# Three row-form projections of a hybrid decoder step turned into column form, with transposes behind them

## The chip, the core and the metric

The kernel runs on one core of a Trainium2 chip. A core has TensorE (matrix products, written to PSUM, a memory of eight banks), VectorE, ScalarE and GpSimd for everything else, and queues that start transfers between the chip's HBM and SBUF, the working memory. The engines run at the same time and wait for each other by semaphores. The metric is device time in microseconds (us) of one execution; lower is better.

## The reference

One layer is computed for 288 tokens: 256 of a prompt and 32 of a sample group, D_MODEL is 2048, everything in float32.

```python
h = RMSNorm(x)
z = einsum('btd,dc->btc', h, w_in)   # a_u, a_v 2048 each, q 2048, six k/v of 512 each, 48, g_a, g_b 2048 each
k_c, k_s, k_w = rope(k_c), rope(k_s), rope(k_w)          # v_c, v_s, v_w as they are
v = layernorm(gelu(a_v));  A = gelu(a_u) * (causal_mix(v) + bias)
B = gated sum of compressed, selected and window attention
x = x + (sigmoid(g_a) * (A @ w_pa) + sigmoid(g_b) * (B @ w_pb)) @ w_o
x = x + experts(RMSNorm(x));  y = RMSNorm(x)
```

The change touches three of the products with 2048 input rows: the 3072 key/value columns of w_in, the 2048 columns of a_v, and w_o.

## The kernel before, in words

**Chunks.** Each large projection streams its weight matrix in chunks of 256 columns. The 2048 rows of a chunk come as 16 slices of 128 rows (index k), in two halves of eight slices; a half is one 1 MB transfer into one of four slots of `ring` (SyncE's queue, L441). A slot is loaded again once `w_used` says that TensorE is done with its last content. An iteration of a loop is two chunks, b = 0 (slots 0, 1) and b = 1 (slots 2, 3). The stages in order of time, with their chunks: key/value (12), the gates' small product and the compressed keys, q (8), attention, v (8), u (8), merge (32, w_pa, w_pb and the gates), w_o (8), and after them the experts.

**Precision.** TensorE multiplies in a rounded format (fp32r). To keep float32 accuracy each operand is split: ScalarE casts a slot to a rounded high part (L712, `round_slot`), VectorE subtracts it from the original for the rest (L1101, `rest_slot`, into `ring_lo`), and TensorE adds up three products: high*high, high*rest and rest*high. PE waits for `w_lo`, the count of rests, before each half.

**Two forms of a chunk.** `split_rows_chunk` (L1675, matmuls on L1689 to L1691) gives tokens as rows: for each k and each of three token tiles (128, 128 and 32 tokens) the tokens are the stationary operand, and 256 weight columns move through. A chunk is 16 x 3 x 3 = 144 matmuls of 256 columns. `split_cols_chunk` (L1694, matmuls on L1706 to L1708) gives output columns as rows: for each k and each of two blocks of 128 weight columns the weights are stationary, and all 288 tokens move. A chunk is 16 x 2 x 3 = 96 matmuls of 288 columns. Before the change key/value, v and w_o use the row form; q, u and merge use the column form.

**PSUM.** Chunk b of the row form fills banks 3b to 3b+2 with one token tile each; that of the column form fills banks 3b and 3b+1. Banks 6 and 7 serve transposes (`group`, L1640), and bank 6 also takes the product of the gates after the key/value stage (L1723).

**Who empties.** Key/value: ScalarE copies chunk 0 (L729, L730), VectorE chunk 1 (L1115, L1116), to `kv`, whose rows are tokens. v: ScalarE applies gelu (L863, L864) to `v_tok`. w_o: VectorE adds to x (L1437, L1438). PE waits for the emptying of a bank pair one iteration before it fills it again. Behind the key/value stage VectorE rotates the keys (L1132 to L1137) and raises `roped`, for which PE waits after the gates' product, before it transposes keys (L1647). Behind v, PE transposes the mixing weights in three groups (L1930, L1931; VectorE empties them at L1056), and then starts u. Behind w_o, ScalarE takes the sums of squares of x (L696) for the second norm.

**Order.** Every engine's order is written out by hand: the lines of an engine's block run in the order of the code, and `loop` writes the first iteration, a hardware loop for the others, and where asked the last.

Of the kernel before, what the change touches and what calls it, by code (L numbers as in the profile page):

```python
# [177 lines left out]
def build(nc, a, outs, cap_debug=None):  # L178
    (y_prompt, y_sample, o_kcp, o_vcp, o_ksp, o_vsp, o_kwp, o_vwp,
     o_kcs, o_vcs, o_kss, o_vss, o_kws, o_vws, o_vchunk) = outs  # L180
    with ExitStack() as ctx:
# [97 lines left out]
        hidcT = sb("hidcT", [P, 2, NSEQ * KVH * NCB])  # L279
        kcT = sb("kcT", [P, NSEQ * KVH * NCB])  # L280
# [91 lines left out]
        for n in ("x_in consts_in small_in_in w_aux_in w1_in wbr_in ln_in ws_in ptab_in "  # L372
# [36 lines left out]
        def hi_slots(n, out_turns):  # L409

            return out_hi if out_turns or (isinstance(n, int) and n >= 2 * M_IT) else ring_hi

# [270 lines left out]
        def _(act):  # L683
# [22 lines left out]
            act.dma_start(wbr, w_view[:, :, C_BR:C_BR + 48]).then_inc(s.wbr_in, 16)  # L706
# [33 lines left out]
            for t in range(3):  # L740
                r = ROWS[t]
                for c, src in enumerate((1, 2, 0)):
                    A(gbr[0:r, t, :, c], ps[0:r, 6, t * 48:(t + 1) * 48].rearrange("p (h c) -> p h c", c=3)[:, :, src], ACT.Sigmoid).then_inc(s.br_done, 1)
# [292 lines left out]
        def _(dve):  # L1036
# [1070 lines left out]
```

## Time and profile before

| what | value |
|---|---|
| time, three runs | 2335.75 us median (2334.84 to 2338.11) |
| the profiled execution | 2326.05 us, span 2324.3 us |
| mean granted TensorE clock | 0.943 of full speed |
| TensorE matmul busy | 2069.4 us, 89% of the span |
| TensorE weight load busy | 1828.0 us, 79% |
| VectorE busy | 1194.6 us, 51% |
| ScalarE busy | 898.5 us, 39% |
| GpSimd busy | 322.6 us, 14% |

The span runs from the first to the last instruction; the execution's own time is 1.75 us longer. Busy time of TensorE's matmuls overlaps: a matmul of the table of lines lasts some 280 ns, while the next one starts some 117 ns later. The cost of a matmul in a stream is therefore read as the time of a stretch divided by the number of matmuls in it, not as its own duration. PEld is the load of a stationary operand, which runs beside the matmul in front of it. In the rows, `L1689` is line 1689 of the kernel, and names behind it are output <- inputs; `mem` is the large SBUF tensor that holds `kv`, `v_tok`, `ring` and others.

### The profile page before, as it was taken

What the parts mean: (1) busy time and instruction counts of PE and PEld (TensorE: products, weight loads), DVE (VectorE), ACT (ScalarE), POOL (GpSimd) and SP (SyncE); (2) the same over time, 40 slices, a digit from 0 to 9 for tenths busy, and PEclk for the clock granted to TensorE, in tenths of its full rate; (3) what the DMA queues carried; (4) which work ended last, traced back from release to release, by engine and by line L of the source; (5) the groups of instructions that cost most, each with busy time, mean ns of one, the idle gap of its engine ahead of it and who ended that gap; (6) DMA issues with size and microseconds to landing.
All of it is one profiled execution on the core that took longest, in us unless ns stands there. A gap on an engine that the chain in (4) does not pass through costs nothing.

```text
span 2324.3 us, 35083 instructions
## 1 busy us (share of the span) xinstructions
PE 2069.4 (89%) x13695; PEld 1828.0 (79%) x13695; DVE 1194.6 (51%) x1232; ACT 898.5 (39%) x954; POOL 322.6 (14%) x254
## 2 busy tenths in 40 slices
PE   4999879889887999989999998997399999999991
PEld 4999759868443998989999998996277777777771
DVE  4322343356222324563334444333388888888874
ACT  3222022124112323323333333112177777777762
POOL 1000100100111200000000000000234444444430
PEclk8999899989998999999999999997599999999995
DMA  6433746600231543535555555354299999999983
GB/s 191 127 121 121 227 144 216 204 14 1 78 104 45 148 126 127 163 95 164 163 163 166 167 168 190 110 172 139 68 330 348 349 342 342 350 355 355 351 289 145
DMA packets 326748, 434.71 MB, mean 187 GB/s; under 512 B 17152, under 2 KB 304432, under 8 KB 314928
## 3 DMA queue, kind: packets, MB, share of 16 engines
q1 hardware_dynamic: 304096, 372.28, 49.1%
q0 software_dynamic: 14576, 47.05, 6.6%
q10 hardware_dynamic: 8000, 14.31, 1.9%
q8 instruction: 55, 0.90, 0.2%
q14 instruction: 21, 0.17, 0.0%
HBM read 432.37 MB, written 33.59 MB: 200 GB/s over the span
## 4 chain that ended last, share of the span: by engine, by line
PE 81%; DVE 7%; ACT 5%; issue 3%; DMA 3%; POOL 0%; ACTq 0%; POOLq 0%; SPq 0%; DVEq 0%
PE ps L1706 9%; PE ps L1708 9%; PE ps L1707 9%; PE ps L1689 7%; PE ps L1690 7%; PE ps L1691 7%; PE ps L2008 7%; PE ps L2010 6%; PE ps L2009 6%; ACT split L940 3%; DVE split L1449 2%; PE ps L1911 2%; PE ps L1751 1%; PE ps L1882 1%; PE ps L1794 1%
## 5 line engine op out<-in xcount | busy, mean ns | idle before, releaser
L1449 DVE TENSOR_TENSOR split<-mem,split 128x2048 fp32r<-128x2048 f32 x192 | 436.2, 2287 | 63.5 <-ACT split L940 63.5
L940 ACT CAST split<-mem 128x2048 fp32r<-128x2048 f32 x192 | 367.0, 1914 | 102.8 <-PE ps L2010 102.7
L1101 DVE TENSOR_TENSOR ring_lo<-mem,ring_hi 128x2048 fp32r<-128x2048 f32 x78 | 178.3, 2290 | 227.1 <-ACT ring_hi L712 225.6
L712 ACT CAST ring_hi<-mem 128x2048 fp32r<-128x2048 f32 x78 | 148.4, 1907 | 360.1 <-DMA mem<-in_w_in 284.1
L1708 PE MATMUL ps<-h_hi,ring_lo 128*128 128x288 f32 x768 | 228.6, 298 | 0.0
L2008 PE MATMUL ps<-split,xgT 128*128 128x512 f32 x512 | 200.7, 392 | 4.7 <-DVE xgT L1551 4.7
L2009 PE MATMUL ps<-split,xgT 128*128 128x512 f32 x512 | 200.3, 391 | 0.0
L2010 PE MATMUL ps<-split,xgT 128*128 128x512 f32 x512 | 200.3, 391 | 0.0
L639 POOL COPY idx_out<-slots 64x1 int32 (+1 forms) x32 | 125.9, 3934 | 294.8 <-DVE mem L1561 294.8
L1690 PE MATMUL ps<-ring_lo,u_lo 128*128 128x256 f32 (+1 forms) x576 | 163.1, 283 | 0.0
L1706 PE MATMUL ps<-h_hi,ring_hi 128*128 128x288 f32 x512 | 152.5, 298 | 5.4 <-DVE ring_lo L1101 5.4
L1708 PE MATMUL ps<-u_lo,ring_lo 128*128 128x288 f32 x512 | 152.7, 298 | 0.0
L1707 PE MATMUL ps<-h_lo,ring_hi 128*128 128x288 f32 x512 | 152.1, 297 | 0.0
L1101 DVE TENSOR_TENSOR ring_lo<-mem,vu_hi 128x1024 fp32r<-128x1024 f32 x64 | 75.5, 1222 | 137.8 <-ACT vu_hi L712 137.7
L1708 PEld LDWEIGHTS ps<-h_hi,ring_lo 128*128 128x128 f32 x768 | 145.9, 190 | 0.0
L2008 PE MATMUL ps<-split,hidT 128*128 128x512 f32 x256 | 105.4, 412 | 29.1 <-DVE hidT L1556 29.1
L1689 PE MATMUL ps<-ring_hi,u_lo 128*128 128x256 f32 (+1 forms) x432 | 121.9, 282 | 5.4 <-DVE ring_lo L1101 5.4
L1691 PE MATMUL ps<-ring_hi,q_lo 128*128 128x256 f32 (+1 forms) x432 | 121.2, 281 | 0.0
L616 POOL MEMSET mem<- 64x2048 f32 x1 | 1.8, 1797 | 835.5 <-DVE mem L1077 835.5
L2008 PEld LDWEIGHTS ps<-split,xgT 128*128 128x128 f32 x512 | 96.8, 189 | 25.5 <-DVE xgT L1551 5.0
L1689 PE MATMUL ps<-out_hi,m_hi 128*128 128x256 f32 (+1 forms) x384 | 109.3, 285 | 8.0 <-DVE m_lo L1181 8.0
L1689 PE MATMUL ps<-vu_hi,h_hi 128*128 128x256 f32 (+1 forms) x384 | 108.8, 283 | 7.1 <-DVE ring_lo L1101 7.1
(373 smaller groups left out, 5120.6 us busy)
## 6 DMA issues: line engine op xcount, KB each, us to landing
mem<-in_w_in SPq DMA_DIRECT2D x104, 1024.0 KB, 5.1
mem<-in_w_gate SPq DMA_DIRECT2D x128, 512.0 KB, 6.4
mem<-in_w_up SPq DMA_DIRECT2D x128, 512.0 KB, 8.7
mem<-in_w_down SPq DMA_DIRECT2D x64, 1024.0 KB, 9.6
mem<-in_w_pa SPq DMA_DIRECT2D x16, 1024.0 KB, 5.4
mem<-in_w_pb SPq DMA_DIRECT2D x16, 1024.0 KB, 5.4
mem<-in_w_o SPq DMA_DIRECT2D x16, 1024.0 KB, 5.4
xt<-in_cache_k_cmp POOLq DMA_DIRECT2D x16, 256.0 KB, 3.3
```

The source lines that it names most:

```text
L940: nc.scalar.copy(split[slot][:, 0], staging[q]).then_inc(done, 1)
L1101: ins = V.tensor_tensor(ring_lo[:, u, k], ring[:, u, k], hi[:].bitcast(F32), ALU.subtract)
L1449: V.tensor_tensor(split[slot][:, 1], staging[q], split[slot][:, 0].bitcast(F32), ALU.subtract).then_inc(done, 1)
L1689: M(out, hi[:, x, rows], w[:, k - k0], start=(x == 0), stop=False)
L1690: M(out, hi[:, x, rows], ring_lo[:, u, k], start=False, stop=False)
L1691: ins = M(out, lo[:, x, rows], w[:, k - k0], start=False, stop=(x == KT - 1))
L1706: M(out, w[:, k - k0, cols], hi[:, x, :], start=(x == 0), stop=False)
L1707: M(out, w[:, k - k0, cols], lo[:, x, :], start=False, stop=False)
L1708: ins = M(out, ring_lo[:, u, k, cols], hi[:, x, :], start=False, stop=(x == KT - 1))
L2008: M(out, x[:, 0, col:col + P], w[0], start=start, stop=False)
L2009: M(out, x[:, 0, col:col + P], w[1], start=False, stop=False)
L2010: return M(out, x[:, 1, col:col + P], w[0], start=False, stop=stop)
```

## The change

The three stages use `split_cols_chunk`; `split_rows_chunk` is gone. What a chunk leaves in PSUM has the output columns as rows, while `kv`, `v_tok` and x need tokens as rows. So each chunk is copied out to SBUF whole (`cols_at[b]`, 128 x 576; with gelu in the v stage), and `turn(b)` puts it back as rows with six TensorE transposes: three token tiles by two blocks of 128 columns, into banks 6 and 7 (b = 0) or 2 and 5 (b = 1). Then ScalarE (key/value, b = 0) or VectorE (all others) copies or adds these rows to where they went before. PE issues a chunk's transposes behind a later chunk: in key/value chunk 0 behind chunk 1 and chunk 1 behind chunk 0 of the next iteration, in v and w_o each behind the chunk that follows it. At the end of key/value the transposes of the last chunk 1 stand behind the gates' product, which moves to bank 0; at the end of v and of w_o the last two follow each other. `cols_at[1]` is the tensor `hidcT`, which is idle in these stages. The gates' weights count on the semaphore of the small inputs, so that one is free for `cols_turned`. The callers of the column form in q, u and merge change only in how they pass a pair of counts.

```diff
+        cols_at = [sb("cols0", [P, 2, TOK]), hidcT]
+        turn_banks = ((6, 7), (2, 5))
...
+        def rows_of(b):
+
+            full, part = turn_banks[b]
+            return ps[:, full].rearrange("p (t c) -> p t c", t=2), ps[0:NS, part, 0:256]
...
             def kv_even(i):
                 more = not (isinstance(i, int) and i == KV_IT - 1)
+                full, part = rows_of(0)
                 if more:
                     round_slot(ring_hi, 0, i * 16 + 32)
+                act.wait_ge(s.w_used, chunk_done(i, 0))
+                nc.scalar.copy(cols_at[0][:], ps[:, 0:2, 0:TOK]).then_inc(s.kv_ev_act, 1)
+                if more:
                     round_slot(ring_hi, 1, i * 16 + 32)
-                act.wait_ge(s.w_used, chunk_done(i, 0))
-                nc.scalar.copy(kv[:, 0:2, ds(i * 512, 256)], ps[:, 0:2, 0:256])
-                nc.scalar.copy(kv[0:NS, 2, ds(i * 512, 256)], ps[0:NS, 2, 0:256]).then_inc(s.kv_ev_act, 1)
+                    round_slot(ring_hi, 2, i * 16 + 32)
+                act.wait_ge(s.cols_turned, i * 2 + 1)
+                nc.scalar.copy(kv[:, 0:2, ds(i * 512, 256)], full)
+                nc.scalar.copy(kv[0:NS, 2, ds(i * 512, 256)], part).then_inc(s.kv_ev_act, 1)
                 if more:
-                    round_slot(ring_hi, 2, i * 16 + 32)
                     round_slot(ring_hi, 3, i * 16 + 32)
...
-                    A(v_tok[:, 0:2, ds(i * 512 + b * 256, 256)], ps[:, 3 * b:3 * b + 2, 0:256], ACT.Gelu_apprx_tanh)
-                    A(v_tok[0:NS, 2, ds(i * 512 + b * 256, 256)], ps[0:NS, 3 * b + 2, 0:256], ACT.Gelu_apprx_tanh).then_inc(s.v_ev, 1)
+                    A(cols_at[b][:], ps[:, 3 * b:3 * b + 2, 0:TOK], ACT.Gelu_apprx_tanh).then_inc(s.v_ev, 1)
...
-                for u in range(4):
-                    w_rounded(i + 2 * M_IT + 1, u, True)
+                for b in range(2):
+                    w_rounded(i + 2 * M_IT + 1, 2 * b, True)
+                    act.wait_ge(s.w_used, chunk_done(i + IT_O, b))
+                    nc.scalar.copy(cols_at[b][:], ps[:, 3 * b:3 * b + 2, 0:TOK]).then_inc(s.v_ev, 1)
+                    w_rounded(i + 2 * M_IT + 1, 2 * b + 1, True)
...
+                if not (isinstance(i, int) and i == 0):
+                    kv_rows(i - 1)
+                if more:
                     rest_slot(ring_hi, 1, i * 4 + 6)
+                    rest_slot(ring_hi, 2, i * 4 + 7)
                 dve.wait_ge(s.w_used, chunk_done(i, 1))
-                V.tensor_copy(kv[:, 0:2, ds(i * 512 + 256, 256)], ps[:, 3:5, 0:256])
-                V.tensor_copy(kv[0:NS, 2, ds(i * 512 + 256, 256)], ps[0:NS, 5, 0:256]).then_inc(s.kv_ev_dve, 1)
+                V.tensor_copy(cols_at[1][:], ps[:, 3:5, 0:TOK]).then_inc(s.kv_ev_dve, 1)
                 if more:
-                    rest_slot(ring_hi, 2, i * 4 + 7)
                     rest_slot(ring_hi, 3, i * 4 + 8)

+            def kv_rows(i):
+                full, part = rows_of(1)
+                dve.wait_ge(s.cols_turned, i * 2 + 2)
+                V.tensor_copy(kv[:, 0:2, ds(i * 512 + 256, 256)], full)
+                V.tensor_copy(kv[0:NS, 2, ds(i * 512 + 256, 256)], part).then_inc(s.kv_ev_dve, 1)
+
             loop(dve, ch, KV_IT, kv_odd, last=True)
-
-            dve.wait_ge(s.kv_ev_act, KV_IT)
-            dve.wait_ge(s.kv_ev_dve, KV_IT)
+            kv_rows(KV_IT - 1)
+
+            dve.wait_ge(s.kv_ev_act, 2 * KV_IT)
+            dve.wait_ge(s.kv_ev_dve, 2 * KV_IT)
             for t in range(3):
                 r = ROWS[t]
...
+            def v_rows(i, b):
+
+                full, part = rows_of(b)
+                dve.wait_ge(s.cols_turned, i * 2 + (T_V + b + 1))
+                V.tensor_copy(v_tok[:, 0:2, ds(i * 512 + b * 256, 256)], full)
+                V.tensor_copy(v_tok[0:NS, 2, ds(i * 512 + b * 256, 256)], part).then_inc(s.kv_ev_dve, 1)
+
             def v_rest(i):
+                new = isinstance(i, int) and i == 0
+                if not new:
+                    v_rows(i - 1, 0)
                 for u in range(4):
                     rest_slot(vu_hi, (u + 2) % 4, i * 4 + (S_V + u + 3))
+                    if u == 1 and not new:
+                        v_rows(i - 1, 1)

             loop(dve, ch, V_IT, v_rest)
+            v_rows(V_IT - 1, 0)
+            v_rows(V_IT - 1, 1)

             for half in range(2):
                 evac(wsT[:, 4 * half:4 * half + 4, :], lambda p: p.rearrange("p (g i) -> p g i", g=4))
             evac(wssT, lambda p: p[0:NS, 0:256].rearrange("p (g i) -> p g i", g=AG))
-            dve.wait_ge(s.v_ev, 2 * V_IT)
+            dve.wait_ge(s.kv_ev_dve, T_V + 2 * V_IT)
             for t in range(3):
...
             def w_o(i):
-                for b in range(2):
-                    dve.wait_ge(s.w_used, chunk_done(i + IT_O, b))
-                    x2_ = xt[:, 0:2, ds(i * 512 + b * 256, 256)]
-                    x1_ = xt[0:NS, 2, ds(i * 512 + b * 256, 256)]
-                    V.tensor_tensor(x2_, x2_, ps[:, 3 * b:3 * b + 2, 0:256], ALU.add)
-                    V.tensor_tensor(x1_, x1_, ps[0:NS, 3 * b + 2, 0:256], ALU.add).then_inc(s.wo_ev, 1)
-                    w_rest(i + 2 * M_IT + 1, 2 * b, True)
-                    w_rest(i + 2 * M_IT + 1, 2 * b + 1, True)
+                new = isinstance(i, int) and i == 0
+                if not new:
+                    o_rows_in(i - 1, 0)
+                w_rest(i + 2 * M_IT + 1, 0, True)
+                if not new:
+                    o_rows_in(i - 1, 1)
+                for u in range(1, 4):
+                    w_rest(i + 2 * M_IT + 1, u, True)
+
+            def o_rows_in(i, b):
+                full, part = rows_of(b)
+                dve.wait_ge(s.cols_turned, i * 2 + (T_O + b + 1))
+                x2_ = xt[:, 0:2, ds(i * 512 + b * 256, 256)]
+                x1_ = xt[0:NS, 2, ds(i * 512 + b * 256, 256)]
+                V.tensor_tensor(x2_, x2_, full, ALU.add)
+                V.tensor_tensor(x1_, x1_, part, ALU.add).then_inc(s.wo_ev, 1)

             dve.wait_ge(s.x_in, 96)
             loop(dve, ch, O_IT, w_o, last=True)
+            o_rows_in(O_IT - 1, 0)
+            o_rows_in(O_IT - 1, 1)
             norm(1, 4)
...
-            def split_rows_chunk(b, hi, lo, slots, n, x_split):
-
+            def turn(b):
+
+                full, part = turn_banks[b]
+                for t in range(3):
+                    r = ROWS[t]
+                    bank, at = (full, t * 256) if t < 2 else (part, 0)
+                    for c in range(2):
+                        ins = T(ps[0:r, bank, at + c * P:at + (c + 1) * P], cols_at[b][:, c, t * P:t * P + r], ident)
+                ins.then_inc(s.cols_turned, 1)
+
+            def split_cols_chunk(b, hi, lo, slots, n, x_split):

                 for half in range(2):
                     u = 2 * b + half
                     pe.wait_ge(s.w_lo, n + (u + 1))
                     if x_split:
                         pe.wait_ge(s.x_lo, x_split[half])
-                        ...
-            def split_cols_chunk(b, hi, lo, slots, n, x_split):
-
-                for half in range(2):
...
                 new = isinstance(i, int) and i == 0
-                after(pe, s.kv_ev_act, i)
-                split_rows_chunk(0, hkv_hi, hkv_lo, ring_hi, i * 4, (3, 3) if new else None)
-                after(pe, s.kv_ev_dve, i)
-                split_rows_chunk(1, hkv_hi, hkv_lo, ring_hi, i * 4, None)
+                split_cols_chunk(0, hkv_hi, hkv_lo, ring_hi, i * 4, (3, 3) if new else None)
+                if not new:
+                    pe.wait_ge(s.kv_ev_dve, i * 2 - 1)
+                    turn(1)
+                split_cols_chunk(1, hkv_hi, hkv_lo, ring_hi, i * 4, None)
+                pe.wait_ge(s.kv_ev_act, i * 2 + 1)
+                turn(0)

             loop(pe, None, KV_IT, kv_)

-            pe.wait_ge(s.wbr_in, 16)
+            pe.wait_ge(s.small_in_in, 64)
             for t in range(3):
                 for k in range(KT):
-                    ins = M(ps[0:ROWS[t], 6, t * 48:(t + 1) * 48], hT[:, k, t * P:t * P + ROWS[t]], wbr[:, k, :],
+                    ins = M(ps[0:ROWS[t], 0, t * 48:(t + 1) * 48], hT[:, k, t * P:t * P + ROWS[t]], wbr[:, k, :],
                             start=(k == 0), stop=(k == KT - 1))
             ins.then_inc(s.br_full, 1)
+            pe.wait_ge(s.kv_ev_dve, 2 * KV_IT - 1)
+            turn(1)
             pe.wait_ge(s.roped, 1)
             pe.wait_ge(s.br_done, 9)
             for br in range(2):
...
-                    if not (isinstance(i, int)):
-                        pe.wait_ge(s.v_ev, i * 2 + (b - 1))
-                    split_rows_chunk(b, h_hi, h_lo, vu_hi, i * 4 + S_V, (6, 7) if isinstance(i, int) and b == 0 else None)
+                    n = i * 2 + b
+                    split_cols_chunk(b, h_hi, h_lo, vu_hi, i * 4 + S_V, (6, 7) if isinstance(i, int) and b == 0 else None)
+                    if not (isinstance(n, int) and n == 0):
+                        turn_v(n - 1, 1 - b)
+
+            def turn_v(n, b):
+                pe.wait_ge(s.v_ev, n + 1)
+                pe.wait_ge(s.kv_ev_dve, n + (T_V - 1))
+                turn(b)

             loop(pe, None, V_IT, v_)
+            turn_v(2 * V_IT - 1, 1)
+            pe.wait_ge(s.kv_ev_dve, T_V + 2 * V_IT - 1)

             pe.wait_ge(s.ws_masked, 2)
...
+                    n = i * 2 + b
                     new = isinstance(i, int) and i == 0 and b == 0
-                    split_rows_chunk(b, m_hi, m_lo, out_hi, i * 4 + (S_M + 8 * M_IT), (12, 13) if new else None)
+                    split_cols_chunk(b, m_hi, m_lo, out_hi, i * 4 + (S_M + 8 * M_IT), (12, 13) if new else None)
+                    if not (isinstance(n, int) and n == 0):
+                        turn_o(n - 1, 1 - b)
+
+            def turn_o(n, b):
+                pe.wait_ge(s.v_ev, n + (2 * V_IT + 1))
+                after(pe, s.wo_ev, n - 1)
+                turn(b)

             loop(pe, None, O_IT, w_o)
+            turn_o(2 * O_IT - 1, 1)
             pe.wait_ge(s.wo_ev, 2 * O_IT)
```

## Rows read from the trace of the kernel before

**Rows 1.** The page: the chain that ended last, share of the span by engine.
```profile
PE 81%; DVE 7%; ACT 5%; issue 3%; DMA 3%; POOL 0%; ACTq 0%; POOLq 0%; SPq 0%; DVEq 0%
```

**Rows 2.** Stretches: start:end length, busy us and (count) per engine, clock, DMA share, GB/s.
```profile
41.40:246.20 204.80, 204.80 (x1728) 199.98 (x1729) 57.34 (x39) 45.96 (x40) 0.00 (x0) 0.99 0.38 118
760.00:897.60 137.60, 137.60 (x1152) 133.83 (x1152) 39.71 (x33) 36.90 (x46) 8.63 (x11) 0.99 0.48 136
1450.00:1587.90 137.90, 137.90 (x1152) 133.86 (x1151) 40.39 (x29) 25.44 (x14) 0.00 (x0) 0.99 0.43 137
904.30:1007.70 103.40, 103.40 (x769) 103.40 (x768) 58.49 (x54) 33.19 (x37) 0.00 (x0) 0.99 0.48 153
1031.00:1441.70 410.70, 410.66 (x3072) 410.43 (x3072) 175.99 (x107) 140.76 (x101) 0.00 (x0) 0.99 0.52 162
```

**Rows 3.** Two stretches at the start of the key/value stage, same columns.
```profile
44.00:47.00 3.00, 3.00 (x16) 2.78 (x15) 3.00 (x3) 0.24 (x1) 0.00 (x0) 0.50 0.03 5
47.00:50.00 3.00, 3.00 (x28) 2.93 (x27) 0.96 (x1) 0.00 (x0) 0.00 (x0) 1.00 0.00 0
```

**Rows 4.** Waits of PE inside key/value and inside q: us in total, times, longest.
```profile
PE ps L1689 <- DVE ring_lo L1101: 5.4, 1, 5.4
PE ps L1706 <- ACT mem L789: 2.6, 1, 2.6
```

**Rows 5.** Timeline, end of v to start of u: start, us, line, operation, idle before.
```profile
897.56 0.91 PEld L1647 LDWEIGHTS ps<-cst,mem 128*128 128x128 f32 x8
...
898.73 1.97 ACT L712 CAST vu_hi<-mem 128x1024 fp32r<-128x1024 f32 x2
...
900.74 2.36 DVE L1101 TENSOR_TENSOR ring_lo<-mem,vu_hi 128x1024 fp32r<-128x1024 f32 x2 [6.87 <-ACT vu_hi L712]
903.01 1.79 DVE L1056 COPY mem<-ps 128x512 f32<-128x512 f32 x3
...
904.29 0.61 PE L1706 MATMUL ps<-h_hi,vu_hi 128*128 128x288 f32 x1
```

**Rows 6.** Two stretches in which PE only transposes 128x128 tiles, columns as Rows 2.
```profile
264.00:266.00 2.00, 1.87 (x8) 1.57 (x8) 0.77 (x2) 0.00 (x0) 0.00 (x0) 0.50 1.03 370
269.90:271.30 1.40, 1.23 (x8) 0.84 (x8) 1.19 (x3) 0.00 (x0) 0.30 (x2) 1.00 0.97 348
```

**Rows 7.** Copies out of PSUM, by line: count, ns min/median/max, first and last start.
```profile
L1115 DVE COPY mem<-ps x6: 691/692/692, 77.9 to 246.4; 128x512 f32 x4, 128x512 f32<-128x512 f32 x2
L1116 DVE COPY mem<-ps x6: 400/402/403, 78.5 to 247.0; 32x256 f32 x4, 32x256 f32<-32x256 f32 x2
L789 ACT COPY mem<-ps x4: 627/632/642, 372.4 to 438.7; 128x576 f32<-128x576 f32 x2, 128x576 f32 x2
```

**Rows 8.** Behind key/value: a piece of the chain, the timeline, and a stretch.
```profile
246.40 11.21 PE ps L1723 x96
...
247.55 0.36 DVE L1132 TENSOR_TENSOR xt<-mem,cst 128x192 f32<-128x192 f32 x1
...
253.16 0.10 DVE L1139 MEMSET stt<- 128x48 f32 x1
...
258.46 2.50 PE L1647 MATMUL ps<-cst,mem 128*128 128x128 f32 x12 [0.85 <-issue]
...
254.00:257.60 3.60, 3.60 (x37) 3.33 (x36) 0.00 (x0) 0.00 (x0) 0.00 (x0) 0.50 1.05 300
```

**Rows 9.** Timeline behind the last matmul of w_o.
```profile
1588.07 0.69 DVE L1437 TENSOR_TENSOR xt<-xt,ps 128x512 f32<-128x512 f32 x1 [16.06 <-PE ps L1691]
...
1589.11 1.91 ACT L696 ACTIVATE mem<-xt 128x2048 f32<-128x2048 f32 x1 [27.54 <-DVE xt L1438]
```

**Rows 10.** What a half chunk costs: its transfer, its cast, its rest.
```profile
mem<-in_w_in SPq DMA_DIRECT2D x104, 1024.0 KB, 5.1
...
L712 ACT CAST ring_hi<-mem 128x2048 fp32r<-128x2048 f32 x78 | 148.4, 1907 | 360.1 <-DMA mem<-in_w_in 284.1
...
L1101 DVE TENSOR_TENSOR ring_lo<-mem,ring_hi 128x2048 fp32r<-128x2048 f32 x78 | 178.3, 2290 | 227.1 <-ACT ring_hi L712 225.6
```

More of the change, by code:

```diff
@@ L371, in build @@
         S = {}
-        for n in ("x_in consts_in small_in_in w_aux_in w1_in wbr_in ln_in ws_in ptab_in "
+        for n in ("x_in consts_in small_in_in w_aux_in w1_in cols_turned ln_in ws_in ptab_in "
                   "page_in0 page_in1 page_in2 page_in3 kx_in0 kx_in1 vx_in0 vx_in1 gate_out gate_in h2_out slot_fill_out slot_out slots_in yp_in0 yp_in1 yp_in2 "
@@ L411, in hi_slots @@
             return out_hi if out_turns or (isinstance(n, int) and n >= 2 * M_IT) else ring_hi
+        T_V, T_O = 2 * KV_IT, 2 * KV_IT + 2 * V_IT
+        def rows_of(b):
+            full, part = turn_banks[b]
+            return ps[:, full].rearrange("p (t c) -> p t c", t=2), ps[0:NS, part, 0:256]
         def chunk_done(it, b):
@@ L705, in _ @@
             act.wait_ge(s.normed, 3)
-            act.dma_start(wbr, w_view[:, :, C_BR:C_BR + 48]).then_inc(s.wbr_in, 16)
+            act.dma_start(wbr, w_view[:, :, C_BR:C_BR + 48]).then_inc(s.small_in_in, 16)
             def round_slot(slots, u, arrived):
@@ L742, in _ @@
                 for c, src in enumerate((1, 2, 0)):
-                    A(gbr[0:r, t, :, c], ps[0:r, 6, t * 48:(t + 1) * 48].rearrange("p (h c) -> p h c", c=3)[:, :, src], ACT.Sigmoid).then_inc(s.br_done, 1)
+                    A(gbr[0:r, t, :, c], ps[0:r, 0, t * 48:(t + 1) * 48].rearrange("p (h c) -> p h c", c=3)[:, :, src], ACT.Sigmoid).then_inc(s.br_done, 1)
             act.wait_ge(s.roped, 1)
@@ L1682, in split_rows_chunk @@
                         pe.wait_ge(s.x_lo, x_split[half])
-                    for k0, w in slots[u]:
-                        for k in range(k0, k0 + w.shape[1]):
-                            x = HALF_K * half + k
-                            for t in range(3):
-                                r = ROWS[t]
-                                out, rows = ps[0:r, 3 * b + t, 0:256], slice(t * P, t * P + r)
-                                M(out, hi[:, x, rows], w[:, k - k0], start=(x == 0), stop=False)
-                                M(out, hi[:, x, rows], ring_lo[:, u, k], start=False, stop=False)
-                                ins = M(out, lo[:, x, rows], w[:, k - k0], start=False, stop=(x == KT - 1))
-                    used(ins)
-            def split_cols_chunk(b, hi, lo, slots, n, x_split):
-                for half in range(2):
-                    u = 2 * b + half
-                    pe.wait_ge(s.w_lo, n + (u + 1))
-                    if x_split:
-                        pe.wait_ge(s.x_lo, x_split + half)
                     for k0, w in slots[u]:
@@ L1768, in q_ @@
                     after(pe, (s.q_ev_act, s.q_ev_dve)[b], i)
-                    split_cols_chunk(b, hq_hi, hq_lo, ring_hi, i * 4 + S_Q, 4 if isinstance(i, int) and i == 0 and b == 0 else 0)
+                    split_cols_chunk(b, hq_hi, hq_lo, ring_hi, i * 4 + S_Q, (4, 5) if isinstance(i, int) and i == 0 and b == 0 else None)
             loop(pe, None, Q_IT, q_)
@@ L1937, in u_ @@
                         pe.wait_ge(s.u_ev, i * 2 + (b - 1))
-                    split_cols_chunk(b, h_hi, h_lo, vu_hi, i * 4 + S_U, 0)
+                    split_cols_chunk(b, h_hi, h_lo, vu_hi, i * 4 + S_U, None)
             loop(pe, None, U_IT, u_)
@@ L1957, in body @@
                         after(pe, s.m_ev_act, n)
-                        split_cols_chunk(0, h_hi, h_lo, ring_hi, n * 4 + S_M, 0)
+                        split_cols_chunk(0, h_hi, h_lo, ring_hi, n * 4 + S_M, None)
                         after(pe, s.m_ev_dve, n)
-                        split_cols_chunk(1, hi, lo, ring_hi, n * 4 + S_M, (8 if first == 0 else 10) if new else 0)
+                        split_cols_chunk(1, hi, lo, ring_hi, n * 4 + S_M, ((8, 9) if first == 0 else (10, 11)) if new else None)
                 return body
@@ L1969, in w_o @@
                 for b in range(2):
-                    if not isinstance(i, int):
-                        pe.wait_ge(s.wo_ev, i * 2 + (b - 1))
+                    n = i * 2 + b
                     new = isinstance(i, int) and i == 0 and b == 0
-                    split_rows_chunk(b, m_hi, m_lo, out_hi, i * 4 + (S_M + 8 * M_IT), (12, 13) if new else None)
+                    split_cols_chunk(b, m_hi, m_lo, out_hi, i * 4 + (S_M + 8 * M_IT), (12, 13) if new else None)
[5 more added lines that the diff above has]
+                turn(b)
             loop(pe, None, O_IT, w_o)
+            turn_o(2 * O_IT - 1, 1)
             pe.wait_ge(s.wo_ev, 2 * O_IT)
```

## The prediction

> **What bounds the kernel now.** I read the chain that ended last first: 81% of it is TensorE's own work, everything else is single digits [rows 1]. So a change of TensorE's work moves the end, unless another engine comes to stand in the way. Then the stretches of the stages [rows 2]. In the three row-form stages PE is busy for the whole of 204.8, 137.6 and 137.9 us, at a clock of 0.99, with VectorE busy for 28 to 29% and ScalarE for 18 to 27%, and the DMA engines at 0.38 to 0.48. The two column-form stages beside them (u 103.4 us, merge 410.7 us) are as full on PE, with the DMA engines at 0.48 to 0.52. Last the waits: inside key/value PE waited for another engine once, 5.4 us ahead of its first matmul; inside q, which has the order of ScalarE and VectorE nearest to the new one, once for 2.6 us for an emptying [rows 4]. So the three stages are TensorE's, and the column form has been fed without gaps at its own, faster pace.
>
> **The chunk.** A stage starts at half clock: 16 matmuls in 3 us at 0.50 (44 to 47 us), then 28 in 3 us at 1.00 [rows 3]. Key/value's slow piece runs from 41.4 to about 46.9 us, 5.5 us, which costs 2.75 us against full clock. I take as much off each of the other starts, as an estimate. The row form: 204.8 + 137.6 + 137.9 = 480.3 us for 1728 + 1152 + 1152 = 4032 matmuls, which are 28 chunks of 144 [rows 2]; less 3 x 2.75 = 8.25 it is 472.05, or 16.86 us a chunk (117 ns a matmul). The column form: u (103.4 - 2.75) / 8 = 12.58 us a chunk, merge (410.7 - 2.75) / 32 = 12.75 us [rows 2]. I take 12.70, that is 132 ns for each of 96 matmuls. So the matmul gets dearer by 13%, but there are a third fewer: the 32 tokens of the third tile cost as much as 128 did, since 256 weight columns moved through either way, and now they are 32 of 288 moving columns. Saved: 28 x (16.86 - 12.70) = 116.4 us. With 12.58 or 12.75 it would be 119.8 or 115.1. The slow starts stay.
>
> The Trainium skill, "TensorE: Matmul & The Clock Gate", section "Back-to-back issue gap", gives a warm gap of N/2.4 + 2.5 ns, which is 109.2 ns for 256 columns and 122.5 ns for 288. An estimate by that page is 28 x (144 x 109.2 - 96 x 122.5) = 110.9 us saved, and a time 5.5 us above mine. The rows show 117 and 132 ns, so both forms are slower than the page has it; the rows decide.
>
> **The transposes.** Each chunk adds six (four of 128 tokens, two of 32; in all of them 128 columns of the identity move, so I count them alike). This kernel has such transposes directly behind a split stream, at full clock: eight weight loads in 0.91 us at the end of v, 114 ns each [rows 5]. At half clock it is eight in the 2.00 us from 264.0, 250 ns each; later eight in at most 1.4 us at 1.00 [rows 6]. Six are 0.69 us at full clock and 1.5 us at half. Inside the stages PE never cools, so 0.69. How many stand inside a stage: 10 of key/value's 12, 6 of 8 in v, 6 of 8 in w_o; the others come under the ends below. 22 x 0.69 = 15.2 us added. Ends for the range: the wait in front of a turn could add nothing or 0.3 us (22 x 0.3 = 6.6; no row here shows a satisfied wait by itself), and all of them at the half-clock price would be 33.0 us.
>
> **What the new orders hide.** The copies out of PSUM get wider and come twice. Two copies of rows took 0.69 + 0.40 us, a copy of 576 columns took 0.63 us on ScalarE [rows 7] (on VectorE I take the 0.69 of 512 columns as near enough). An iteration of key/value then has 4 x 1.9 + 0.6 + 0.9 = 9.1 us on ScalarE and 4 x 2.3 + 0.7 + 1.1 = 11 us on VectorE [rows 7, 10], in 2 x (12.7 + 0.7) = 26.8 us. The order matters more. VectorE's copy of rows of chunk 1 waits for transposes that PE issues behind chunk 0 of the next iteration, and behind that copy stand the rests of slots 1, 2 and 3. A slot is free after its half; then come 5.1 us of transfer, 1.9 us of cast, 2.3 us of rest [rows 10], 9.3 us, and up to 1.8 us of copies. It is needed 26.8 - 6.4 = 20.4 us after it came free. That leaves some 9 us, so nothing of it shows. w_o is alike. v is the tight one, since only two high buffers serve four slots: a cast can start only when PE has left the half. At the end of v: gelu, then 1.97 us of casts, then 2.36 us of rests, ready 5.2 us after the half (903.0 against 897.8) [rows 5]. The new half lasts 6.35 us where the old one had 8.4. So 1.1 us are left, and 1.8 with the turn between; the copies of rows (1.1 us) stand behind the rests and not ahead of them. u has had the same race, and PE was busy in all of its 103.4 us [rows 2]. I take nothing, and 8 x 1 us as the dear end. PE's waits for a copied chunk are a whole chunk old when it comes to them: free.
>
> **The three ends.** Here nothing covers the new steps.
> Key/value: before, VectorE rotated keys (from 247.55 to 253.26) beside the gates' product (11.2 us, until 257.6), and PE went on at 258.46, 12.2 us behind the last chunk (near 246.25) [rows 2, 8]. After, the last chunk 1 is turned behind the gates' product, and the rotation waits for its rows. PE: turn 0.7, product 11.4, turn at half clock (0.50 already from 254.0 [rows 8]) 1.5; then VectorE: 0.1 to wake, copies 1.0 [rows 7], rotation 5.7, and 0.3 back to PE. That is 20.7 us, so 8.5 us lost. What follows (key transposes, pages, their loads, which wait for PE) shifts as a whole.
> v: before, u began 6.45 us behind the last chunk [rows 5]. After, VectorE has its rests done at 5.2 us again, then rows of chunk 6 (6.3), for which PE waits before the mixing weights' transposes; rows of chunk 7 to 7.4, first emptying to 8.1, third group 0.6: u at 8.75 us. Lost 2.3 us. The two turns hide in that wait.
> w_o: before, the squares started 1.1 us behind the last matmul (which ended near 1588.0) [rows 9]. After: ScalarE's copy until 0.8, last turn until 1.85, VectorE's adds until 3.05: lost 2.0 us.
> Together 12.8 us; bounds 4 and 18 us, as the first could be partly regained or the rotation be later still.
>
> **The sum.** 116.4 - 15.2 - 12.8 = 88.4 us. The profiled execution took 2326.05 us (span 2324.3 and 1.75 around it), so it would become 2237.7 us. It stands 9.7 us under the median of the runs, 2335.75, and I keep that distance: 2335.75 - 88.4 = 2247 us. Nothing in attention, merge or experts changes.
>
> **Rivals.**
> 1. *Dear turns.* Transposes or the switch to them cost the half-clock price: 22 x 0.81 = 17.8 us more, 2265 us. For it: most transposes of this kernel ran at half clock [rows 6]. Against: those in v's end, behind the same kind of matmuls, did not [rows 5].
> 2. *Cheap end of key/value.* The DMA engines are at 1.03 at 264 us [rows 6]; if their backlog drains during the longer wait and the pages then come sooner, the 8.5 us come back: 2239 us. Against: the page loads are set off by PE's own page transposes.
> 3. *The clock falls behind each turn.* A fall costs a start's 2.75 us; 22 of them are 60.5 us: 2308 us. Against, in this trace: PE did nothing but transposes from 264 us, at 0.50, and stood at 1.00 by 269.9 [rows 6], so they raise the clock. The Trainium skill, in the page named above, section "Part 4: PE-mode transpose", says that the gate does not open for transposes, since they don't count as activity in the same way. By that rule this rival is what happens; the trace disagrees.
> 4. *Slower: PE starves for rests in key/value and w_o.* Behind the row copies, VectorE comes too late with `ring_lo`, once an iteration. From 9 us of lateness on PE waits. To eat the 88 us in 10 iterations it takes 9 us of stall each, so a rest path of 29 us for one that takes 11; at 10 us each it is 2347 us, slower than before. Nothing in q or merge, with 162 GB/s [rows 2] and nearly the same order, comes near it.
>
> **How the numbers follow.** My forecast 0.76, rival 1 0.12, rival 2 0.07, rival 3 0.02, rival 4 0.02, and 0.01 for a gain that just vanishes. A measurement of this kernel tells about 0.2% (5 us) from no change. All but the last two cases are faster: 0.97, 0.01 same, 0.02 slower. Range: terms at their good ends (chunks 12.58, end regained) give 2236; at their bad ends (turns at 1.5 us, or waits, v's race and ends together 6.6 + 8 + 5) give 2267.
>
> **What would show it.** Right: stretches of about 162, 108 and 109 us for key/value, v and w_o with PE busy throughout; 96 matmuls in 12.7 us; turns of 0.7 us at clock 1.00; 20 to 21 us between the last chunk of key/value and the key transposes, against 12.2. Wrong: idle time of PE before a column-form matmul, inside a stage, that ends with VectorE's `ring_lo`; a granted clock under 0.97 in a stage; turns of 1.5 us; a shift of q against the end of key/value other than 8.5 us.

## The result, and the profile after

| | median | runs |
|---|---|---|
| kernel before | 2335.30 us | 2330.16 to 2338.11, 4 runs |
| changed kernel | 2232.77 us | 2230.23 to 2233.15, 4 runs |

The ratio is 0.9561, with a 95% interval of 0.9543 to 0.9579: 102.5 us less, where 88.4 were forecast. The time lies 3.2 us under the lower end of the range. The profiled execution of the changed kernel took 2230.23 us (span 2228.6), 95.8 us less than that of the kernel before.

The three stages of the changed kernel, read as in [rows 2]:

```profile
40.40:203.20 162.80, 162.76 (x1218) 162.53 (x1219) 61.24 (x45) 48.49 (x44) 0.00 (x0) 0.98 0.47 149
721.30:829.30 108.00, 108.00 (x804) 107.78 (x805) 45.53 (x45) 35.78 (x39) 8.95 (x12) 0.98 0.62 175
1382.20:1490.60 108.40, 108.37 (x804) 108.26 (x805) 39.85 (x27) 29.66 (x21) 0.00 (x0) 0.97 0.55 176
```

PE is busy throughout, at 0.97 to 0.98: 162.8, 108.0 and 108.4 us where 162, 108 and 109 had been forecast. PE waited for another engine once in the first stage, ahead of its first matmul, as before [rows 4]:

```profile
PE ps L1745 <- DVE ring_lo L1116: 5.4, 1, 5.4
```

A turn in the middle of key/value, on PE's timeline (start, duration, line):

```profile
68.45 0.30 PE L1747 MATMUL ps<-u_lo,ring_lo 128*128 128x288 f32 x1
68.59 0.82 PE L1730 MATMUL ps<-cst,cols 128*128 128x128 f32 x6
69.16 0.38 PE L1745 MATMUL ps<-u_lo,ring_hi 128*128 128x288 f32 x1
69.38 0.29 PE L1746 MATMUL ps<-q_lo,ring_hi 128*128 128x288 f32 x1
```

The six transposes start 0.109 us apart, the two with 32 tokens like the other four. The next matmul starts at 69.16, and the one behind it 0.22 us later, where 0.13 us is usual. From 68.45 to 69.38 it is 0.93 us; without the turn it would be two steps of 0.133 us. So the turn takes 0.66 us, and the stream goes on. The end of key/value, which answers to [rows 8]:

```profile
203.24 10.24 PE L1765 MATMUL ps<-xt,mem 128*128 128x48 f32 x96
...
213.41 0.87 PE L1730 MATMUL ps<-cst,hidcT 128*128 128x128 f32 x6
214.32 0.69 DVE L1141 COPY mem<-ps 128x512 f32<-128x512 f32 x1 [10.78 <-PE ps L1730]
...
215.44 0.36 DVE L1156 TENSOR_TENSOR xt<-mem,cst 128x192 f32<-128x192 f32 x1
...
221.04 0.10 DVE L1163 MEMSET stt<- 128x48 f32 x1
221.25 1.57 PEld L1695 LDWEIGHTS ps<-cst,mem 128*128 128x128 f32 x8 [7.25 <-DVEq L1164]
```

Product, turn, copy and rotation stand in a row, and PE idles 7 us for the copies and the rotation (L1156 on). The end of v, against [rows 5], and of w_o, against [rows 9]:

```profile
829.37 0.82 PE L1730 MATMUL ps<-cst,cols 128*128 128x128 f32 x6
...
832.13 2.36 DVE L1116 TENSOR_TENSOR ring_lo<-mem,vu_hi 128x1024 fp32r<-128x1024 f32 x2 [4.50 <-ACT vu_hi L721]
...
835.47 1.57 PEld L1695 LDWEIGHTS ps<-cst,mem 128*128 128x128 f32 x8 [4.60 <-DVE mem L1378]
```

```profile
1490.61 0.82 PE L1730 MATMUL ps<-cst,cols 128*128 128x128 f32 x6
...
1493.45 1.91 ACT L705 ACTIVATE mem<-xt 128x2048 f32<-128x2048 f32 x1 [2.01 <-DVE xt L1486]
```

### The profile page after: what moved, and what is told of

Read it like the earlier page. It is cut to its first block, busy times and chain, and to the rows that moved or that the text cites. A ratio compares the mean times of both kernels' runs of the same rounds, so it can differ in the third digit from the quotient of the medians.

```text
span 2228.6 us, 32803 instructions
## 1 busy us (share of the span) xinstructions
PE 1968.7 (88%) x12519; PEld 1741.9 (78%) x12519; DVE 1206.4 (54%) x1254; ACT 904.3 (41%) x960; POOL 319.4 (14%) x254
## 4 chain that ended last, share of the span: by engine, by line
PE 80%; DVE 8%; ACT 5%; issue 3%; DMA 3%; POOL 0%; ACTq 0%; SPq 0%; POOLq 0%; DVEq 0%
PE ps L1745 15%; PE ps L1747 15%; PE ps L1746 14%; PE ps L2067 7%; PE ps L2069 7%; PE ps L2068 7%; ACT split L955 3%; DVE split L1497 2%; PE ps L1955 2%; PE ps L1795 1%; PE ps L1926 1%; PE ps L1838 1%; PE ps L1695 1%; PE ps L1730 1%; PE ps L1956 1%
## 5 line engine op out<-in xcount | busy, mean ns | idle before, releaser
L1747 PE MATMUL ps<-h_hi,ring_lo 128*128 128x288 f32 x1024 | 305.3, 298 | 0.0
L1747 PE MATMUL ps<-u_lo,ring_lo 128*128 128x288 f32 x896 | 267.6, 299 | 0.0
L1745 PE MATMUL ps<-u_lo,ring_hi 128*128 128x288 f32 x608 | 183.2, 301 | 14.4 <-DVE ring_lo L1116 11.5
L1747 PEld LDWEIGHTS ps<-h_hi,ring_lo 128*128 128x128 f32 x1024 | 194.6, 190 | 0.0
L1747 PEld LDWEIGHTS ps<-u_lo,ring_lo 128*128 128x128 f32 x896 | 171.2, 191 | 0.0
L1745 PE MATMUL ps<-h_hi,vu_hi 128*128 128x288 f32 x512 | 153.6, 300 | 7.1 <-DVE ring_lo L1116 7.1
L1746 PE MATMUL ps<-h_lo,vu_hi 128*128 128x288 f32 x512 | 152.4, 298 | 0.0
L1745 PEld LDWEIGHTS ps<-u_lo,ring_hi 128*128 128x128 f32 x608 | 117.2, 193 | 15.1 <-issue 14.9
L1746 PE MATMUL ps<-q_lo,ring_hi 128*128 128x288 f32 x416 | 124.1, 298 | 0.0
```

The lines of the kernel that those rows point to most:

```text
L1745: M(out, w[:, k - k0, cols], hi[:, x, :], start=(x == 0), stop=False)
L1746: M(out, w[:, k - k0, cols], lo[:, x, :], start=False, stop=False)
L1747: ins = M(out, ring_lo[:, u, k, cols], hi[:, x, :], start=False, stop=(x == KT - 1))
```

## The experiments

The table is made from the first matmuls and transposes of each stage in the profiles: us from one landmark to the next. "kv" is key/value up to the gates' product; "behind kv" from there to the first page transpose; "v to u" from v's first matmul to u's; "mixing" the products of v with the mixing weights, up to merge; "w_o" up to the first sum of squares. The rest of the 2200 to 2300 us is under "between" (from the first page transpose to v's first matmul) and "other" (what remains).

| profile | kv | behind kv | between | v to u | mixing | w_o | other | span |
|---|---|---|---|---|---|---|---|---|
| before | 204.8 | 17.9 | 495.5 | 144.7 | 22.1 | 139.4 | 1299.9 | 2324.3 |
| r_before | 204.5 | 16.9 | 499.6 | 144.6 | 22.1 | 139.5 | 1300.1 | 2327.3 |
| after | 162.8 | 23.8 | 494.3 | 116.6 | 22.1 | 111.3 | 1297.8 | 2228.6 |
| r_after | 162.1 | 25.2 | 498.5 | 116.6 | 22.1 | 111.3 | 1301.2 | 2237.0 |
| r_after2 | 161.6 | 25.3 | 501.6 | 116.8 | 22.1 | 111.2 | 1298.2 | 2236.8 |
| kv_only | 162.4 | 24.9 | 495.8 | 144.5 | 22.1 | 139.4 | 1299.3 | 2288.4 |
| v_only | 207.0 | 17.5 | 497.7 | 115.9 | 22.1 | 137.7 | 1297.8 | 2295.7 |
| o_only | 204.8 | 18.0 | 500.1 | 144.0 | 31.5 | 110.1 | 1297.2 | 2305.7 |
| turn_twice | 168.8 | 26.1 | 500.1 | 120.5 | 22.1 | 115.6 | 1299.3 | 2252.5 |
| no_third | 144.7 | 17.4 | 498.5 | 103.4 | 22.1 | 98.2 | 1295.8 | 2180.1 |
| end_fix | 163.0 | 18.7 | 493.9 | 116.6 | 22.1 | 111.2 | 1298.7 | 2224.2 |
| end_fix2 | 163.8 | 17.8 | 499.2 | 116.5 | 22.1 | 111.2 | 1300.9 | 2231.5 |
| both_fix | 163.1 | 17.5 | 501.9 | 111.9 | 22.1 | 110.2 | 1300.5 | 2227.2 |
| both_fix2 | 162.9 | 18.9 | 496.6 | 111.9 | 22.1 | 110.3 | 1302.9 | 2225.5 |

### Both kernels again

No edit.

> The kernel before, unchanged, for a second profile and more times on one chip with the others. Theory A (the terms of the sum were right, the miss lies in the execution that was profiled: 2326.05 us is low among its runs): its runs lie at 2330 to 2338 us, and its profile, if it falls there, has its extra 5 to 10 us spread over stretches that the change does not touch (clock at starts, the q rotation, waits for pages, experts), while key/value, v and w_o stand at 204.8, 138 and 138 us again. Theory B (the change moves time outside the three stages): these outer stretches are as in the first profile.

> The changed kernel, unchanged. Theory A: 2230 to 2233 us, ratio 0.955 to 0.958, outer stretches differ from the first profile of it by as much as those of the kernel before differ between its two. Theory B: the stretch from the first q rotation to the first score is 25 us again and not 28.7, and merge starts at full clock again, since the change brings these about.

On one chip: before 2328.21 us in 17 runs (2320.66 to 2338.75) and 2328.10 in 12 more (2321.31 to 2343.32); the changed kernel 2236.72 (2234.74 to 2241.53, 5 runs), ratio 0.9609, interval 0.9587 to 0.9630. That is 91.5 us, not 102.5. Both expectations missed by this: the kernel before did not lie at 2330 to 2338 us but had its median at 2328, near the profiled 2326.05, and the changed kernel lay above its 2230 to 2233. The second profile of the kernel before has its stages within 0.3 us of the first; what differs by a us or more is "behind kv" and "between". Theory B had a gain of its own in the q rotation (25.0 us in the first profile of the changed kernel, 28.7 in that of before). It is 26.3 us now, and 28.7 in r_after2, so it was not the change's. Merge did stay 1.4 us shorter (417.4 us against 418.8 in three profiles of the changed kernel and two of the kernel before), as B had it. But merge also took 417.6 us in no_third, which has the row form, and 418.7 us in turn_twice, which has the column form; so this is not shown to be the change's either.

> The changed kernel once more, beside the two versions built on it. The stretches of key/value, v and w_o and what lies between them and their successors are 91 us shorter than in the kernel before in every profile so far. Theory A: 2231 to 2239 us, ratio 0.957 to 0.962, with the difference to 91 us made by the granted clock in the half idle stretches (products of v with the mixing weights, q rotation, page transposes), which takes either of two levels by execution.

On another chip: before 2326.76 us (2323.04 to 2335.81, 11 runs), changed 2238.37 (2234.13 to 2241.53, 5 runs), ratio 0.9613, interval 0.9594 to 0.9632: 88.4 us. That this is the forecast to the digit is luck: the interval is some 9 us wide.

**What the spread is made of.** Each run comes with its mean granted clock. Over the 40 runs of the kernel before that stood beside the experiments on three chips, the time falls by 1.4 us for each 0.001 of clock (a straight line, correlation -0.87; so some three quarters of the variance go with the clock). Six of them:

```
2320.66 us at 0.948    2328.21 us at 0.944    2338.75 us at 0.935
2322.20 us at 0.946    2332.11 us at 0.940    2343.92 us at 0.938
```

A correlation doesn't say which way it works. One profile of those here, o_only, shows a large piece of it, in a stretch that no edit touched. The mixing products in the kernel before, and in o_only:

```profile
1008.70:1030.80 22.10, 16.16 (x96) 13.01 (x96) 17.00 (x34) 4.33 (x3) 0.00 (x0) 0.91 0.19 59
```

```profile
1012.60:1044.10 31.50, 25.97 (x97) 21.49 (x97) 17.06 (x34) 4.39 (x3) 0.00 (x0) 0.54 0.14 42
```

The same 96 matmuls, VectorE busy for the same 17.0 us, and 9.4 us more, because the granted clock was 0.54 and not 0.91. PE is idle there for part of the time in either. This execution took 2307.43 us, 12 us more than the median of its kernel, so most of its excess lies here; in the other 13 profiles the stretch takes 22.1 us. A second example is the q rotation above. A third is the last turn of key/value: 0.87 us in the profile shown above, 1.20 us in r_after2, 1.54 us in r_after.

### One stage at a time

The kernel before, with one of the three stages in the form that the change gives it; for v and w_o alone the gates' product stays in bank 6. The core of kv_only, whose v and w_o keep split_rows_chunk and their copies; v_only and o_only are made likewise:

```diff
-                split_rows_chunk(0, hkv_hi, hkv_lo, ring_hi, i * 4, (3, 3) if new else None)
+                split_cols_chunk(0, hkv_hi, hkv_lo, ring_hi, i * 4, (3, 3) if new else None)
```

> The kernel before with only the key/value stage in column form. Theory A: stage 162 us instead of 204.7, end of it 7 us longer, so 35 us less than the kernel before, and nothing in v and w_o. Theory B (the change also gains outside the stages): over 40 us.

> The kernel before with only w_o in column form. Theory A: 28 us less than the kernel before, of which all lies between w_o's first matmul and the first sum of squares (139.4 to 111.2 us). Theory B: over 33 us.

> The kernel before with only the v stage in column form. Theory A: 28 us less than the kernel before, all of it between v's first matmul and u's (144.7 to 116.6 us). Theory B (gains outside the stage, or the end of v dearer than thought): over 33 or under 23 us.

| | this | before beside it | ratio (95%) | saved |
|---|---|---|---|---|
| kv_only | 2296.06 | 2327.07 | 0.9874 (0.9851 to 0.9897) | 31.0 |
| o_only | 2295.37 | 2327.07 | 0.9859 (0.9841 to 0.9877) | 31.7 |
| v_only | 2297.09 | 2326.76 | 0.9880 (0.9856 to 0.9904) | 29.7 |

Expected were 35, 28 and 28 us. Each timed figure is uncertain by some 4 to 6 us, so the differences from these, and the sum of 92.4 us, tell little by themselves. The profiles tell more: the stages alone come near what they are together, kv at 162.4 us and 24.9 behind it (35.4 us less than in the first profile of before), v to u at 115.9 (28.8 less), w_o at 110.1 (29.3 less). So the parts add up, and a gain elsewhere doesn't show. The stage rows of the three (that of w_o runs on to the first sum of squares):

```profile
40.60:203.00 162.40, 162.35 (x1218) 162.12 (x1219) 61.29 (x45) 48.48 (x44) 0.00 (x0) 0.99 0.47 149
```

```profile
762.70:870.30 107.60, 107.60 (x806) 107.45 (x807) 45.54 (x45) 35.78 (x39) 8.93 (x12) 0.99 0.62 175
```

```profile
1462.50:1572.60 110.10, 108.96 (x816) 108.22 (x816) 41.76 (x31) 30.25 (x22) 0.00 (x0) 0.99 0.55 176
```

### The third token tile left out

```diff
-                            for t in range(3):
+                            for t in range(3 if x == 0 else 2):
...
-                                ins = M(out, lo[:, x, rows], w[:, k - k0], start=False, stop=(x == KT - 1))
+                                ins = M(out, lo[:, x, rows], w[:, k - k0], start=False, stop=(x == KT - 1 or t == 2))
```

> The kernel before, which leaves out the products of the third token tile (the 32 sample tokens) in the three row-form stages for all slices but the first: 45 of 144 matmuls a chunk, 1260 in all. Theory A (a matmul costs by the columns that move, whatever the width of the stationary operand): 1260 x 117 ns = 147 us less than the kernel before. Rival (a 32-column stationary operand is cheaper, since its load takes 109 ns and not 190, and the gain of the column form comes from elsewhere): 100 us less or under, and the remaining matmuls come to more than 117 ns each.

The 32 sample tokens so lack most of their products in these stages; the kernel is for the clock alone. 2187.69 us against 2328.21, ratio 0.9403 (0.9379 to 0.9427): 140.5 us, where theory A had 147 and the rival at most 100. By stage: 60.1 us for 540 matmuls in key/value (111 ns each), 41.3 for 360 in v (115 ns), 41.3 for 360 in w_o (115 ns). What is left:

```profile
40.70:185.40 144.70, 144.66 (x1190) 144.28 (x1190) 57.85 (x39) 46.01 (x40) 0.00 (x0) 0.98 0.53 167
```

With a cold start of 2.75 us taken off, 12 x 99 = 1188 matmuls take 119.5 ns each. So a matmul on 32 stationary columns costs 93 to 96% of one on 128. The narrow load, 109 ns against 190 in the lines of the kernel before, buys next to nothing, and theory A holds but for those few per cent: what moves is paid for. The timeline of the kernel before shows it directly. Matmuls on 128 and on 32 stationary columns (`128*128`, `128*32`) both start 0.12 us apart:

```profile
868.39 0.28 PE L1690 MATMUL ps<-ring_lo,h_hi 128*128 128x256 f32 x1
868.51 0.28 PE L1691 MATMUL ps<-vu_hi,h_lo 128*128 128x256 f32 x1
868.63 0.28 PE L1689 MATMUL ps<-vu_hi,h_hi 128*32 128x256 f32 x1
868.75 0.28 PE L1690 MATMUL ps<-ring_lo,h_hi 128*32 128x256 f32 x1
868.87 0.28 PE L1691 MATMUL ps<-vu_hi,h_lo 128*32 128x256 f32 x1
868.99 0.28 PE L1689 MATMUL ps<-vu_hi,h_hi 128*128 128x256 f32 x1
```

### Each turn twice

```diff
-                for t in range(3):
+                for t in [t for again in range(2) for t in range(3)]:
```

> The changed kernel with every turn's six transposes issued twice, so 28 x 6 = 168 transposes more. Theory A (a turn costs only its stream time, 0.57 to 0.69 us, where PE is the bound): 22 turns inside the stages and two at the ends of v and w_o as well as the two of key/value add 25 to 27 times 0.6 to 0.69, 15 to 18 us more than the changed kernel. Rival (transposes are nearly free behind a full stream, or hidden): under 5 us. Rival (each switch or half-clock transposes at 1.5 us): over 35 us.

2254.14 us against 2236.72 for the changed kernel on the same chip: 17.4 us, 0.62 us for each of 28 turns, and inside theory A's 15 to 18.

```profile
40.70:209.50 168.80, 168.80 (x1284) 168.27 (x1285) 61.52 (x45) 48.92 (x44) 0.00 (x0) 0.99 0.46 143
```

Against r_after key/value grows by 6.7 us for 11 turns, 0.61 us each; v to u by 3.9 us, for the six turns inside v, 0.65 each; w_o by 4.3 us, of which 1.0 at its bare end. A turn costs 0.6 us: neither free nor at half clock.

### The turn ahead of the product

```diff
+            pe.wait_ge(s.kv_ev_dve, 2 * KV_IT - 1)
+            turn(1)
             pe.wait_ge(s.small_in_in, 64)
             for t in range(3):
...
             ins.then_inc(s.br_full, 1)
-            pe.wait_ge(s.kv_ev_dve, 2 * KV_IT - 1)
-            turn(1)
```

> The changed kernel with the last turn of key/value issued ahead of the gates' product instead of behind it, so that VectorE's key rotation runs beside the product again. Theory A (the 7 to 8 us lost behind key/value are turn, copy of rows and rotation in series behind the product): PE goes from the last chunk through turn, a short wait for VectorE's copy, turn and product to the key transposes in 14 us instead of 18 to 19, so the stretch from the product's first matmul to the first page transpose falls from 24 or 25 us to 17 or 18, while the stage before it grows by 0.8 to 1.1 us; 4 to 6 us in all. Rival (the pages' transfers were the bound there, and what comes before them costs nothing): no change within 2 us, and PE waits for page transfers by as much more.

> end_fix beside the changed kernel on one chip. Theory A: 4 to 6 us less than the changed kernel. Rival (what it gains is given back by the pages' loads): within 2 us of it.

end_fix: 2229.56 us, ratio 0.9585 (0.9568 to 0.9602). end_fix2, beside the changed kernel: 2231.23 us (2229.25 to 2233.08) against 2238.37 (2234.13 to 2241.53), 7.1 us less, with no overlap of the runs. The profile of end_fix2 (PE's turn and product, VectorE's first and last step of the rotation, key transposes):

```profile
204.00 0.87 PE L1730 MATMUL ps<-cst,hidcT 128*128 128x128 f32 x6 [0.20 <-DVE hidcT L1134]
...
204.72 11.25 PE L1767 MATMUL ps<-xt,mem 128*128 128x48 f32 x96
206.03 0.36 DVE L1156 TENSOR_TENSOR xt<-mem,cst 128x192 f32<-128x192 f32 x1
...
211.63 0.10 DVE L1163 MEMSET stt<- 128x48 f32 x1
216.00 0.19 ACT L756 ACTIVATE gbr<-ps 128x16 f32<-128x16 f32 x1 [9.85 <-PE ps L1767]
216.81 2.50 PE L1695 MATMUL ps<-cst,mem 128*128 128x128 f32 x12 [0.85 <-issue]
```

The rotation ends at 211.7 us, under a product that runs until 216, and "behind kv" is 17.8 us, as in the kernel before. The cost is a wait of 0.2 us and the turn, which now count under "kv". Kv and behind kv together take 181.7 and 181.6 us in these two profiles, and 186.6 to 187.3 in the three of the changed kernel: 5 to 6 us less, as by theory A's 4 to 6. The timed 7.1 us is more than that; the rest is within the spread. "Between", which has the pages' loads, took 493.9 and 499.2 us, where the changed kernel has 494.3 to 501.6, so they gave nothing back that shows.

### And the end of v

Besides the turn ahead of the product, the last round of v leaves its u == 3 to the evacuation of the mixing weights' transposes, which goes first:

```diff
-            loop(dve, ch, V_IT, v_rest)
+            loop(dve, ch, V_IT, v_rest, last=True)
             v_rows(V_IT - 1, 0)
             v_rows(V_IT - 1, 1)
             for half in range(2):
                 evac(wsT[:, 4 * half:4 * half + 4, :], ...)
+            rest_slot(vu_hi, 1, V_IT * 4 + (S_V + 2))
```

> end_fix, and at the end of v VectorE copies the last two chunks' rows and empties the first two groups of mixing weights ahead of the rests of u's second slot. By the trace of the changed kernel u began 8.6 us behind v's last matmul, of which 4.6 us were PE's wait for the copied rows, which stood behind those rests. Theory A: u begins some 4.5 us behind the last matmul; with end_fix 8 to 10 us less than the changed kernel, 0.3 to 0.45% of the time. Rival (then u waits in its first chunk for the rest of the second slot): the 4 us come back as a wait of PE for ring_lo.

> both_fix beside the other two. Its first profile had u begin 4.6 us earlier and u's first chunks wait 2.3 us for a rest, since VectorE's statistics of v stand in front of it. Theory A: 2 us less than end_fix, 6 to 8 us less than the changed kernel. Rival: the same as end_fix within 1 us.

both_fix: 2228.85 us, ratio 0.9571 (0.9556 to 0.9587), beside end_fix at 2229.56. both_fix2: 2229.77 (2227.14 to 2230.66), beside end_fix2 at 2231.23 and the changed kernel at 2238.37. So it beats both kernels, by 8.6 us the changed one; against end_fix it is 0.7 and 1.5 us, too little to tell theory A's 2 us from the rival's 1. v to u fell by 4.7 us, from 116.6 to 111.9, and u grew from 104.8 to 107.1 or 107.2 us:

```profile
PE ps L1746 <- DVE ring_lo L1116: 2.3, 1, 2.3
```

Half of it turned into a new wait: VectorE's statistics of v (7.2 us) stand ahead of u's next rests, and u now comes to them sooner.

## Why the prediction was wrong

**The distance between profile and median: this step failed.** "It stands 9.7 us under the median of the runs, 2335.75, and I keep that distance." The profiled execution at 2326.05 us was an ordinary one: the medians of before beside the experiments are 2328.21, 2327.07 and 2326.76. The three runs shown lay high. Their distance belonged to those runs and is not something that every run of a kernel carries: the profiled execution of the changed kernel stood 2.5 us under the median of its runs in the first comparison, 1.9 us above it in r_after, and was the median in r_after2. From the profile alone the forecast was 2237.7 us; the changed kernel's ten later runs on two chips have medians of 2236.72 and 2238.37. In the comparison that counts, the changed kernel came at 2232.77, at a clock of 0.941 to 0.942 (0.935 to 0.941 in the ten later runs). The clocks of the first three runs of before are not on record, so that they were low there is inferred from the other 40, not shown.

The gain came out 14.1 us larger than forecast, 102.5 for 88.4. Of this 6.7 us are the two distances (9.3 us before and 2.5 after, from profile to median), 3.9 us the stages and their ends in the two profiles, which is the sum's own error, and 3.5 us stretches that the change leaves alone. The second pair of profiles puts the sum's error at 1.9 us. The range had no term for what differs between runs of one kernel, some 20 us; with one, the time would have been inside. Its lower end is also 1 us too high by its own terms: 2247 less 3.4 (chunks at 12.58) and 8.5 is 2235.

**The chunk, right.** Stages forecast at 162, 108 and 109 us measured 162.8, 108.0 and 108.4. The reason given, that 32 tokens cost what 128 do, was tested and holds to within 7%. The prediction's estimate by the Trainium skill, "TensorE: Matmul & The Clock Gate", took a formula that the section "Back-to-back issue gap" gives for an isolated matmul and says to be off in a stream of loads and matmuls; so the 117 and 132 ns of these streams do not show the formula wrong.

**The turns, nearly right.** 0.69 us was taken; 0.66 is what the timeline shows and 0.61 to 0.65 what doubling them adds. The eight loads in 0.91 us from which it came were read to the end of the last one: the transposes themselves start 0.108 us apart there, as they do in the turns, whether they load 128 columns or 32. Over 22 turns that is 1 to 2 us of the sum. Rivals 1 and 3 fell: a turn inside a stage neither costs 1.5 us nor lowers the clock, which stood at 0.97 to 0.98 in the three stages.

**The hidden orders, right.** No wait of PE for `ring_lo` appeared inside a stage (rival 4), in v neither, whose race I had kept a dear end for.

**The ends, the sum's own error.** Key/value: 8.5 us lost by the forecast, of which 0.7 are a turn that the table counts under "kv"; "behind kv" grew by 5.9 us in the first profile, and by 7.3 to 8.4 in the two later ones against either profile of before. The key transposes began 18.8, 20.3 and 20.4 us behind the last chunk, where 20 to 21 had been named. The first profile had the gates' product in 10.2 us and its last turn in 0.87 us, where I had 11.4 and the half-clock price of 1.5 us, which r_after shows. From the last matmul's start to u's first it was 8.7 us in v, 1.9 more than before where 2.3 was forecast; to the squares behind w_o 3.0 us, 1.6 more where 2.0 was forecast. Together the ends cost 9.5 us in the first pair of profiles and about 12 in the second, for 12.8 in the sum. Rival 2 fell: the stretch was not given back, and putting the turn first regained it.

**The sum.** kv, behind kv, v to u and w_o together fell from 506.8 us to 414.5 in the first profiles, 92.3 us, and by 90.3 from r_before to r_after; 88.4 were forecast. In the first pair the chunks and turns inside the stages saved 101.8 us and the ends took 9.5 back, where 101.2 and 12.8 had been forecast. So the mechanism held, and what missed was the distance from profile to median, with a smaller part in the ends.

## What to carry to other kernels

Put on the moving side of TensorE the dimension that doesn't divide by 128, when the other one does: a tile of 32 stationary columns costs 93 to 96% of a full one, so 288 tokens as stationary tiles take 3 matmuls where the weights take 2 only little longer ones (204.8 against 162.8 us for key/value), and six transposes, 0.6 to 0.7 us a chunk, buy the layout back. Look at the last round of a stage by itself: a step that is free inside the loop (turn, then copy) stands bare at its end, and here moving one turn ahead of an 11 us product was worth 5 to 7 us. And before a forecast is tied to a few runs, ask what in them takes two levels: a mean clock beside each run tells it.

## What the runs showed of the hardware

The granted clock of stretches in which PE is busy only in part differs from one execution to the next. For one and the same program it was 0.79, 0.82 and 0.57 in the q rotation of the changed kernel (25.0, 26.3 and 28.7 us in after, r_after and r_after2). In the mixing products, whose code is the same in all, it was 0.54 in o_only and about 0.9 in the other 13 profiles (31.5 and 22.1 us). The times of the kernel before spread over 23 us in 2328, and go with the mean clock, 1.4 us for each 0.001; that the clock makes most of this spread is likely from these pieces, not shown for every run. In the dense stages the clock stood at 0.97 to 0.99 in every profile, and they repeat better (apart from the runs that move or double turns or leave products out): v and w_o within 1.8 us in either form, key/value 161.6 to 162.8 us in column form and 204.5 to 207.0 in row form.

That a load of 32 stationary columns, with a recorded duration of 109 ns against 190 ns, makes the matmul in a stream only 4 to 7% cheaper was not expected either. With full loads the starts lie 119.5 ns apart for 256 moving columns (key/value of no_third), 133 ns for 288 (key/value of the changed kernel) and 227 ns for 512 (the experts, L2008 to L2010 of the kernel before). That is 0.42 ns a column from 256 to 288 and again from 288 to 512, and some 12 ns besides, an estimate from these three.

Transposes of float32 behind such a stream ran at its clock: 0.11 us from one to the next, with 128 or with 32 stationary columns, and 0.21 us in the last turn of key/value in r_after, at half clock.
